# The compressed branch's softmax in a fused decoder step: exponentials and scaling by ScalarE, one head at a time

### What does this kernel compute?

```python
s = jnp.einsum('bqgrd,bngd->bgrqn', q, kc) * scale + tbl[:, :, t5_bucket(dist)]
p_cmp = masked_softmax(s, dist >= 0)
o_cmp = jnp.einsum('bgrqn,bngd->bqgrd', p_cmp, vc)
...
return gates[:, :, 0] * o_cmp + gates[:, :, 1] * o_slc + gates[:, :, 2] * o_win
```

### Which lines change?

VectorE no longer subtracts the maximum from the scores, no longer sums the exponentials and no longer multiplies them with the weight. ScalarE takes the exponential of each head by itself, with the negated maximum as bias and the sum collected along; and it multiplies each head's weights by gate over sum in a scaled copy, one group later. The load of `tri` counts on another semaphore, since the change has need of a new one (`cmp_rec`).

```diff
@@ ScalarE, p_exp
-                    sc_.activation(pcmp[:, :, :, 0:w].rearrange("p r g n -> p (r g) n"),
-                                   p_scores(n, r).rearrange("p (x n) -> p x n", n=HD)[:, :, 0:w], ACT.Exp
-                                   ).then_inc(s["exp_done"], 1)
+                    for r_ in range(GQ):
+                        for g in range(KVH):
+                            k = KVH * r_ + g
+                            op = sc_.activation(pcmp[:, r_, g, 0:w], p_scores(n, r)[:, HD * k:HD * k + w], ACT.Exp,
+                                                bias=cmax[:, k:k + 1], accum_out=csum[:, k:k + 1])
+                    op.then_inc(s["exp_done"], 1)
...
+            def c_scale(n):
+
+                i, w = GROUPS[n][0], g_width(n)
+                sc_.wait_ge(s["cmp_rec"], i + 1)
+                for r in range(GQ):
+                    for g in range(KVH):
+                        k = KVH * r + g
+                        op = sc_.activation(pcmp[:, r, g, 0:w], pcmp[:, r, g, 0:w], ACT.Copy, scale=crec[:, k:k + 1])
+                op.then_inc(s["cmp_scaled"], 1)
...
+                if r == 1 and q and rider(q - 1) is not None:
+                    c_scale(rider(q - 1))
@@ VectorE, c_center
-                link2(dve.tensor_reduce(cmax, flat, AX, ALU.max, negate=True))
-                dve.tensor_tensor(flat, flat, cmax[:, :, None].to_broadcast([P, 2 * GQ, w]), ALU.add).then_inc(s["score_in"], 1)
-
-            def c_scale(n):
-
-                i, w = GROUPS[n][0], g_width(n)
-                flat = pcmp[:, :, :, 0:w].rearrange("p r g n -> p (r g) n")
+                dve.tensor_reduce(cmax, flat, AX, ALU.max, negate=True).then_inc(s["score_in"], 1)
+
+            def c_weights(n):
+
+                i = GROUPS[n][0]
                 dve.wait_ge(s["exp_done"], NSJ + LASTJOB[n] + 1)
-                link2(dve.tensor_reduce(csum, flat, AX, ALU.add))
+                if i:
+                    dve.wait_ge(s["cmp_scaled"], i)
                 link2(dve.reciprocal(crec, csum))
                 gate = kvtok[:, i, KVC:KVC + NH].rearrange("p (g r) -> p r g", g=KVH)
                 rg = crec.rearrange("p (r g) -> p r g", g=KVH)
-                link2(dve.tensor_tensor(rg, rg, gate, ALU.mult))
-                dve.tensor_tensor(flat, flat, crec[:, :, None].to_broadcast([P, 2 * GQ, w]), ALU.mult
-                                  ).then_inc(s["cmp_scaled"], 1)
+                dve.tensor_tensor(rg, rg, gate, ALU.mult).then_inc(s["cmp_rec"], 1)
```

More of the change, by code:

```diff
@@ L452, in build @@
             "const_in pack_in table_in table4_in gain_in x_in0 x_in1 x_in2 x_in3 x_in4 x_in5 x_in6 x_in7 x_in8 state_in z_in0 z_in1 z_in2 chan_in poolw_in "
-            "tri_in table_mm table_ev stab_mm stab_ev fvec_ev fvec_out btab_in tsel_done prep "
+            "table_mm table_ev stab_mm stab_ev fvec_ev fvec_out btab_in tsel_done prep "
             "sq_done ms_done rstd_done xn_done turn_x evac_xa evac_xd state_turn state_ev "
@@ L458, in build @@
             "late_zero turn_fill turn_drain page_in0 page_in1 page_in2 page_in3 cmpw_in0 cmpw_in1 cmpw_in2 cmpw_used cmp_half cmp_sum cmp_ev posr_in "
-            "gate_mm gate_ev qbd_done score_mm score_in exp_done sum_read cmp_scaled turn_drain_d probT_used keys_used out_done rec_done scaled pl_done o_half o_ev v_pad split_done k_in q_in0 q_in1 q_in2 prob_zero "
+            "gate_mm gate_ev qbd_done score_mm score_in exp_done sum_read cmp_rec cmp_scaled turn_drain_d probT_used keys_used out_done rec_done scaled pl_done o_half o_ev v_pad split_done k_in q_in0 q_in1 q_in2 prob_zero "
             "x2_in0 x2_in1 x_pad mixH_done mixL_done raw_in0 raw_in1 wH_done wL_done unit_mm third_mm out_ev rest_ev "
@@ L575, in _ @@
                 sp.dma_start(poolbd[r, g // 2, r], A["pool_w"][0, g]).then_inc(s["poolw_in"], 16)
-            sp.dma_start(tri[:, :], A["c_tri"]).then_inc(s["tri_in"], 16)
+            sp.dma_start(tri[:, :], A["c_tri"]).then_inc(s["posr_in"], 16)
             sp.dma_start(posr[:, 0, 0:HD], A["cmp_pe_k"][0]).then_inc(s["posr_in"], 16)
@@ L903, in _ @@
             pe.wait_ge(s["kvt_d"], NT + 1)
-            pe.wait_ge(s["posr_in"], 64)
+            pe.wait_ge(s["posr_in"], 80)
             for kv in range(2):
@@ L1446, in round_w @@
                 sc_.copy(wH[:, par, 0:nk, :], wraw[:, par, 0:nk, :]).then_inc(s["wH_done"], 1)
+            def c_scale(n):
[6 more added lines that the diff above has]
+                op.then_inc(s["cmp_scaled"], 1)
             late_exp = []
-            for _, _, jobs, tiles in steps():
+            for q, r, jobs, tiles in steps():
                 for job in late_exp:
@@ L1779, in _ @@
             dve.wait_ge(s["btab_in"], 16)
-            dve.wait_ge(s["tri_in"], 16)
+            dve.wait_ge(s["posr_in"], 80)
             def biased_max(job, sc, w, adds):
@@ L1919, in _ @@
                 if r == 3 and rider(q) is not None:
-                    c_scale(rider(q))
+                    c_weights(rider(q))
                 for n, x in tiles:
```

### Where does the old version spend its time?

The page is one execution under the profiler, slowest core; times in us unless marked ns, Lnnn a source line. Parts: engine busy times, 40 slices in busy tenths (PEclk is TensorE's granted clock), DMA queues, the critical chain, the costliest instruction groups (busy, mean ns, idle before and its releaser), DMA issues.

```text
span 1513.1 us, 22442 instructions
## 1 busy us (share of the span) xinstructions
PE 1422.4 (94%) x8759; PEld 1330.7 (88%) x8759; DVE 792.3 (52%) x1541; ACT 488.1 (32%) x984; POOL 452.5 (30%) x453
## 2 busy tenths in 40 slices
PE   6999999888788888899999999999999999999997
PEld 6999988656566666699999999999999999999996
DVE  5489933226889997522433343435243434435257
ACT  5122124236776776422321121111112111112123
POOL 1113201466888889134210001010101101010105
PEclk9999999999999999899999999999999999999998
DMA  7731114943111102133110202112020202021112
GB/s 201 190 69 42 46 31 125 288 115 88 43 28 29 27 3 43 29 85 99 56 42 18 71 23 66 44 41 72 16 74 15 74 18 67 26 62 50 35 49 115
DMA packets 165817, 99.00 MB, mean 65 GB/s; under 512 B 35650, under 2 KB 160537, under 8 KB 165633
## 3 DMA queue, kind: packets, MB, share of 16 engines
q1 hardware_dynamic: 163217, 88.71, 21.4%
q0 software_dynamic: 2496, 8.88, 2.2%
HBM read 78.33 MB, written 13.19 MB: 60 GB/s over the span
## 4 chain that ended last, share of the span: by engine, by line
PE 78%; DVE 11%; ACT 4%; issue 4%; DMA 1%; SPq 1%; POOL 0%; POOLq 0%; DVEq 0%; ACTq 0%
PE psA L1077 16%; PE psB L1077 16%; PE psC L1077 16%; PE psA L790 4%; PE psB L790 4%; PE psC L790 4%; PE psC L739 3%; DVE small L1835 2%; PE psA L1106 2%; DVE probL L1886 2%; PE psB L1106 2%; PE psC L1106 2%; PE psD L739 1%; DVE ybuf L1670 1%; ACT probH L1324 1%
## 5 line engine op out<-in xcount | busy, mean ns | idle before, releaser
L2224 POOL TENSOR_TENSOR hid<-hid,rstdB 128x352 f32<-128x352 f32 x66 | 74.8, 1164 | 628.9 <-ACT hid L1507 628.9
L1446 ACT CAST wH<-wraw 128x1024 fp32r<-128x1024 f32 (+1 forms) x132 | 86.8, 658 | 259.7 <-PE psC L1077 178.0
L1904 DVE TENSOR_TENSOR wL<-wraw,wH 128x1024 fp32r<-128x1024 f32 (+1 forms) x132 | 107.2, 813 | 37.3 <-ACT wH L1446 37.2
L2201 POOL TENSOR_SCALAR wide<-wide,small 128x128 f32<-128x128 f32 (+7 forms) x64 | 109.3, 1725 | 24.0 <-DVE small L1878 23.8
L1077 PE MATMUL psA<-gH,wH 128*128 128x352 f32 x352 | 113.9, 324 | 0.1
L1077 PE MATMUL psB<-gH,wH 128*128 128x352 f32 x352 | 113.7, 323 | 0.0
L1077 PE MATMUL psC<-gH,wH 128*128 128x352 f32 x352 | 113.5, 322 | 0.0
L1077 PE MATMUL psA<-gH,wL 128*128 128x352 f32 x352 | 113.0, 321 | 0.0
L1077 PE MATMUL psA<-gL,wH 128*128 128x352 f32 x352 | 112.9, 321 | 0.0
L1077 PE MATMUL psB<-gH,wL 128*128 128x352 f32 x352 | 112.9, 321 | 0.0
L1077 PE MATMUL psC<-gL,wH 128*128 128x352 f32 x352 | 112.9, 321 | 0.0
(11 more groups left out here) (430 smaller groups left out, 4120.6 us busy)
## 6 DMA issues: line engine op xcount, KB each, us to landing
wraw<-in_w_gu SPq DMA_DIRECT2D x44, 512.0 KB
wraw<-in_w_down SPq DMA_DIRECT2D x80, 128.0 KB
zraw<-in_w_in SPq DMA_DIRECT2D x12, 512.0 KB
xa<-in_x_prompt SPq DMA_DIRECT2D x8, 512.0 KB, 8.7
pages<-in_cache_cmp_kv SPq DMA_DIRECT2D x32, 128.0 KB, 2.5
qS<-qH SPq DMA_DIRECT2D x32, 128.0 KB, 2.4
qS<-qL SPq DMA_DIRECT2D x32, 128.0 KB, 2.4
xs<-in_x_prompt SPq DMA_DIRECT2D x8, 512.0 KB, 3.8
```

The source lines that it names most:

```text
L1446: sc_.copy(wH[:, par, 0:nk, :], wraw[:, par, 0:nk, :]).then_inc(s["wH_done"], 1)
L1904: dve.tensor_tensor(wL[:, par, 0:nk, :], wraw[:, par, 0:nk, :], wH[:, par, 0:nk, :].bitcast(F32), ALU.subtract).then_inc(s["wL_done"], 1)
L2201: pool.tensor_scalar(p, p, precs[q % 4][:, r:r + 1], None, ALU.mult).then_inc(s["scaled"], 1)
L2224: pool.tensor_tensor(hid[:, n, :], hid[:, n, :], rstdB[:, c0:c0 + cw], ALU.mult).then_inc(s["up_scaled"], 1)
```

### How long did it take before?

| what | value |
|---|---|
| median of three runs | 1511.42 us (1508.46 to 1513.57) |
| profiled execution | 1514.9 us, its span 1513.1 us |
| busy TensorE / VectorE / ScalarE / GpSimd | 1422.4 / 792.3 / 488.1 / 452.5 us |
| prompt attention, roughly | 345 to 600 us |
| first and last softmax maximum of the compressed groups | 350.6 and 564.7 us |

### What happened to the run time?

Run time stayed within half a per cent, up by 0.29%.

The kernel with the change takes 1518.15 us (median of 13 runs, 1514.67 to 1520.88) against 1513.02 us of the kernel before on the same chips. The ratio is 1.0029, with a 95% interval from 1.0018 to 1.0040: slower by 4.4 us (0.0029 x 1513), between 2.7 and 6.1.

The account below looks back on a forecast made before the run. Between 345 and 600 us no engine was taken as full, VectorE nearest; jobs pass between TensorE, VectorE and ScalarE through few PSUM places, so helper delays reach TensorE. Sum: -7 + 11.5 = +4.5 us, 1516 us, range 1503 to 1530.

Parts of the forecast that it names:

- slower by over 0.3%: Whole kernel: the outcome given chance 0.45, against 0.28 for within 0.3% and 0.27 for faster by over 0.3%.
- both ways: Attention, 345 to 600 us: ScalarE's bursts, longer than its idle gaps of about 1 us, hold back next exponential and `probH`.
- The gain on VectorE: Compressed group, eight blocks: three passes at 0.45 us leave VectorE, 10.8 us in all, about 7 us on the path.
- The load of ScalarE: Compressed group: eight exponentials with reads 3.2 us, eight copies 1.7 us more; about 4.5 us per block, 36 in all.
- 11.5 us of it not absorbed: Attention, 345 to 600 us: 11 to 12 us of ScalarE's added 36 us lengthen the kernel.
- The blocks: Blocks 0 to 2: VectorE gains only 0.7 to 1.2 us, burst costs the same; last blocks: the two about cancel.
- The strongest way to the other side: Attention: VectorE truly limits, ScalarE's 73 us idle swallow bursts, nearly all 10.8 us gained, 1502 us; faster by over 0.3%: 0.27.

### Why was the prediction right?

The forecast was 1516 us, slower by 4.5 us, as a loss on ScalarE of 11.5 us that outweighs a gain on VectorE of 7 us. The kernel took 1518.15 us, 4.4 us slower by the ratio (interval 2.7 to 6.1). The forecast holds in direction, size and mechanism; that the two agree to 0.1 us is luck, since the shares of 7 in 10.8 us and of 11 to 12 in 36 us were taken and not worked out. The measured loss lies right at the bound of 0.3% (4.5 us), so that "slower by over 0.3%", which was given the largest chance, is neither shown nor excluded; that it is slower is.

**The main cause.** ScalarE has to do sixteen short instructions, and eight reads of sums, where it did one exponential, and it does them in two bursts in the order of its program. They hold up what stands behind them: the next exponentials, which free the PSUM places that TensorE needs for scores, and the casts that turn the transposed weights into `probH`. With VectorE left as it was and a lighter form of the same instructions added to ScalarE, the kernel took 5.7 us more. With the change in the first four blocks of queries alone it took 5.6 us more, in the last four alone 1.1 us less (2.7 less to 0.6 more): the loss lies in the short blocks. In these four blocks TensorE's idle time until ScalarE freed a place for scores grew from 7.1 to 10.7 us, and that until VectorE had done a `probL` from 6.4 to 8.1 us. The forecast named both ways, the next exponential and `probH`. Block 3 shows the second: the cast to `probH` stands behind a burst of eight exponentials of 2.09 us, and VectorE idles for 1.43 us.

The order of the program is what does it: the tile that this cast reads had been transposed by 409.64 us, and the cast begins at 413.09, when the last read of the burst has begun at 413.00. The Trainium skill, page "PSUM — Partial Sum Buffer", section "Engine vs sequencer instructions", says that ScalarE's queue is a strict FIFO. The trace agrees: at 413.09 us the cast follows the whole burst, though its tile was ready before the burst began.

**The gain on VectorE, 10.8 us of which 7 on the path: right.** The three passes took 10.8 us in the trace before, and with them left out and ScalarE as before the kernel was 6.8 us faster (4.5 to 8.9). Blocks 3, 5 and 6, at full clock on both sides, are 1.2 to 1.3 us shorter each; in block 1 the 0.28 us are hardly more than the scatter of 0.2 us. In that one execution the last block was 3.3 us shorter, at a clock of 1.00 against 0.97, so that a part of the gain there may be the clock's.

**The load of ScalarE, 36 us: too large.** The prediction added the length of an exponential and that of the read of its sum, 3.2 us for eight heads. It took 0.217 us for an exponential, and with a bias column one is longer than that (0.27 us); but in the trace it overlaps with the read: heads of 31 columns follow one another by 0.26 us although they last 0.27 and the read 0.19, and the burst is 2.1 us. Eight copies were put at 1.7 us, and eight of 31 columns took 1.78. ScalarE's busy time grew by 26.0 us, not 36.

**11.5 us of it not absorbed: right in size, though from a load too large.** The change is 0.29% above the kernel before and the kernel with VectorE relieved alone 0.45% below it, so ScalarE's load on a relieved VectorE costs 0.74%, 11.2 us (roughly 8 to 14 us with both intervals). That is 43% of 26.0 us and not the 32% of 36 us that was assumed; two errors cancelled.

**The blocks: right in kind.** It was said that blocks 0 to 2 lose and the last ones about cancel. Block 1 lost 2.98 us (about 1.4 of them to the clock, see the last section), block 2 0.65, and block 3, which the forecast did not name, 1.46; blocks 5 and 6 won 0.41 and 0.59. In these long blocks the lighter load by itself cost nothing (-0.02 and 0.00 us), but the change's load took back more than half of what VectorE's relief alone is worth there (1.17 and 1.30 us). So in the last blocks the two nearly cancel, with a small gain left.

**The strongest way to the other side**, that ScalarE's idle time swallows the bursts and the time falls to 1502 us: it holds for the lighter load alone in blocks 5 and 6, where ScalarE is busy 72% of the time before the change, and not in blocks 1 to 3, where it is busy 70 to 80%. So the busy share alone doesn't tell the two apart; what differs beside the length is the size of the pieces next to the burst, and that wasn't tried by itself.

A rival is out as the main cause: that the loss is TensorE's lower granted clock around 345 to 380 us (0.90 before, 0.85 after). The fastest kernel of all, with VectorE relieved alone, had 0.80 there, and block 3 lost 1.46 us at a clock of 1.00 on both sides. Executions with the same mean clock (0.984 to 0.986) differ too: 1512.9 us on average before, 1516.9 after, 1505.1 with VectorE relieved alone. In block 1 the clock has a part, about 1.4 of the 2.98 us, and there it fell only in the kernels that give ScalarE bursts in that block.

### What carries over to other kernels?

Work that is cheap as one wide instruction is not cheap as eight narrow ones: 8 x 31 columns of exponential took 0.36 us in one piece and 2.1 us by heads with bias and sum, most of it fixed cost. Before moving work off the busiest engine, look at what stands behind the new work in the order of the engine that takes it; if that is what another engine waits for, here TensorE for its score places and VectorE for `probH`, the time saved comes back as a wait. The Trainium skill, page "Perfetto Trace Analysis", section "Optimizing Scalar/DVE Operations", says that offloading to ScalarE may make sense if VectorE is saturated, and that grouping into larger operations can improve throughput if the engine is saturated. Neither was saturated here: in blocks 1 to 3 VectorE was busy 81 to 92% of the time before and ScalarE 80 to 87% after, and the many small operations cost 5.6 us in the short blocks all the same.

### What did the runs show of the hardware that was not expected?

A bias or scale that comes from a column of memory lengthens each ScalarE instruction: an exponential of 31 columns took 0.27 to 0.29 us with a bias column and 0.18 to 0.21 us without, a copy of them 0.31 us on average with a scale column and 0.22 us with a constant. The Trainium skill, page "ScalarE: Activation LUTs", section "What ACT_TABLE_LOAD costs", gives about 93 ns for each such operand; this agrees.

TensorE's granted clock followed the bursts in block 1: it was 1.00 there in the three kernels with one wide exponential and no copies in that block (before, VectorE relieved alone, change in the late blocks only), and 0.91 in all five others. In the change TensorE had waited 0.76, 0.70 and 1.63 us in this block ahead of the first slow matmul at 367.46 us; in the kernel before it had waited 0.34 and 1.63 us by the same matmul, and the clock did not fall. The same matmuls, from the scores after the wait of 1.63 us to the second transposes, then took 3.12 us (367.46 to 370.58) against 1.73 (368.89 to 370.62), and one of 512 columns 0.78 us against 0.48. So about 1.4 of the 2.98 us lost there are the lower clock, which came with the bursts.

The last block varies with the clock, and not by the change: with the change in all blocks it took 56.84 us at a mean clock of 0.97, with the change in the last four blocks alone, which is the same code there, 55.05 us at 1.00. In this block TensorE waits, by way of `probH`, while ScalarE waits for the first weights of the output projection and rounds them. In the kernel before that idle time was 3.09 us, and the granted clock was 0.50 from 607.5 to 609.0 us, the lower level of 1.2 GHz (the timeline of TensorE):

```profile
605.90 0.86 PE L739 MATMUL psC<-cpk,wide 128*128 128x128 f32 x4 [3.09 <-DVE probL L1886]
606.42 0.78 PE L1049 MATMUL psD<-probH,vS 128*128 128x512 f32 x1
```

With the exponentials alone on ScalarE it was 2.39 us, the clock stayed at 1.00, the level of 2.4 GHz, and the same matmul took 0.48 us:

```profile
606.86 0.65 PE L739 MATMUL psC<-cpk,wide 128*128 128x128 f32 x4 [2.39 <-DVE probL L1897]
607.27 0.48 PE L1049 MATMUL psD<-probH,vS 128*128 128x512 f32 x1
```

The block took 57.19 us in the first and 54.84 us in the second, and for that it is left out of the comparison of blocks.
